# Value projections moved from the first four to the last four slots of an attention stage, and three PSUM banks for the other projections

## The chip, the cores and the metric

The kernel runs on all eight cores of one Trainium2 chip. Each core computes one sequence of the batch, with no exchange between cores. The time of a run is that of the slowest core, in microseconds (us). Three runs of the kernel before took 815.58, 820.90 and 866.47 us, with a median of 820.9.

## The reference, cut to what matters

One encoder layer: an RMS norm, one wide input projection, a state-space branch (`u_a`), an attention branch (`q`, `k`, `v`), gates and an output projection. Two parts of it meet here. The attention has 8 head slots, and each slot has three queries (one per dilation) but one key and one value:

```python
u_a, z_a, q, k, v, z_b, g = jnp.split(proj, SPLITS, axis=-1)
q = rope_partial(rms_norm(q, q_norm_w), pos)      # q: 3 patterns x 8 slots x 64
k = rope_partial(rms_norm(k, k_norm_w), pos)      # v is neither normalised nor rotated
for p_idx, (window, dilation) in enumerate(((128, 1), (512, 4), (2048, 16))):
    o, lse = dilated_band_attention(q[:, :, p_idx], k, v, window, dilation)
...
y_s = bidir_s5(u_a, ...)                          # a scan over the 2048 tokens, both ways
```

## The kernel before, in words

The program is written by hand: five engines, each with its own list of instructions in order, joined by semaphores (`S("name")`, waits by count). After a first part (norm, transposes, first projections, inputs of the scan) two things run side by side, and a last part follows that needs both.

**The scan** is all on GpSimd (POOL): 128 steps, each of three or six small tensor operations (L529), and between them POOL issues the DMAs that copy weights to DRAM scratch in bf16 (`wglu_d`, `wps_d`, `wpa_d`, `wg_d`, `wo_d`, L519 and L526). VectorE finishes the last states of the scan in ten pieces, `late_states(0)` to `late_states(9)`: the first eight stand in its list in every second slot of the last attention stage, so there VectorE waits for the scan; piece 7 is in slot 19.

**The attention** goes by head pairs: four stages, `hp` 0 to 3, of 20 slots and one or two more to drain. The groups of scores are in the order of `GLIST`: four C slots (0 to 3, dilation 16), and then A, B, E, F four times (slots 4 to 19). In each slot:

- TensorE (PE) makes `scores` of the slot into PSUM banks 4 and 5, which it may do only when ScalarE (ACT) has made the exponentials of the slot before (`exp`). ACT makes `exp`, VectorE (DVE) multiplies by the mask, and PE multiplies with the values a slot later (`products`; A and B together in the slot after B).
- In slots 0 to 15 of stages 0 to 2, PE projects one tile of 128 tokens of the next head pair's queries and keys (`proj`, 8 matmuls of 512 columns with the weights `WA`). ACT squares it, DVE reduces, rotates and normalises it (`qbf`, semaphore `qn`), PE transposes it (`turn`, with the identity matrix) and ACT copies it to `QKT`.
- In slots 0 to 3, PE also projects the values of the next head pair: 4 tiles in a slot, 32 matmuls of 128 columns (`values`), all into the one bank 2. ACT copies that bank to `VA` (`v_evac`, semaphore `v_ev`), and the next four tiles wait for that copy.
- After an F slot ACT makes three small instructions on the denominators (`rden`), which stand in its list ahead of the next `exp`.

`proj` uses banks 0 and 1 in turn up to tile 3 and banks 0 to 2 from tile 4 on, when the values are out of bank 2. The last stage projects nothing for attention; it runs the gate projection (`gate`) and `k_group` in its slots.

**SyncE (SP)** carries the value tiles: for each quarter of the tokens two stores from `VA` to DRAM (`vtok`), and, when all eight have landed, 16 loads (L430, L434) that bring them back in the order of dilations 16 and 4. The first `products` that need them are in slot 6 of the stage that uses them. Then SP loads the next pair's `WA`. SP's list is in order as well.

Of the kernel before, what the change touches and what calls it, by code (L numbers as in the profile page):

```python
# [8 lines left out]
BF16 = mybir.dt.bfloat16  # L9
# [150 lines left out]
def build():  # L160
# [10 lines left out]
    ut_d = nc.dram_tensor("ut_d", [128, 8192], BF16).ap()  # L171
    kall_d = nc.dram_tensor("kall_d", [16, 32, 15, 16], BF16).ap()

    wa_d = [nc.dram_tensor("wa_d%d" % i, [128, 8, 5, 128], BF16).ap() for i in range(1, 4)]
    wza_d = nc.dram_tensor("wza_d", [128, 8, 512], BF16).ap()
    wg_d = [nc.dram_tensor("wg_d%d" % i, [128, 8, 512], BF16).ap() for i in range(4)]
    wglu_d = nc.dram_tensor("wglu_d", [128, 4, 1024], BF16).ap()
# [12 lines left out]
    M = Names()  # L190
# [4 lines left out]
    def sb(name, at, shape, dt):  # L195
        return nc.alloc_sbuf_tensor_at(name, shape, dt, offset=at)
# [20 lines left out]
    M.HB = [sb("HB%d" % i, HB_ + 4096 * i, [128, L], BF16) for i in range(4)]  # L217
    M.QKT = [sb("QKT%d" % i, (QK0, QK1)[i], [128, 4, L], BF16) for i in range(2)]
    M.VA = [sb("VA%d" % i, (VA0, VA1)[i], [128, 3, 16, 192], BF16) for i in range(2)]
    M.WA = sb("WA", WA_, [128, 8, 5, 128], BF16)  # L220
    M.sq = [sb("sq%d" % i, TMP + 2048 * i, [128, 8, 64], F32) for i in range(2)]
    M.qbf = [sb("qbf%d" % i, TMP + 4096 + 1024 * i, [128, 8, 64], BF16) for i in range(4)]
    M.rope = sb("s_rope", TMP + 8192, [128, 2, 16, 2, 16], F32)
# [131 lines left out]
    def szb_stored(q):  # L355

        i = q % 7
        return S("d_szb%d" % i if i < 3 else "d_x%d" % (i - 3)), (0 if i < 3 else 64) + 16 * (q // 7 + 1)

    def proj_bank(n):  # L360

        hp, i = divmod(n, 16)
        return (i - 4) % 3 if hp and i >= 4 else n % 2

    def load_wa0(eng, blk):

# [5 lines left out]
    def sync_program():  # L372
# [62 lines left out]

        def load_WA(hp):
            Y.wait_ge(S("pq"), 16 * hp)
            Y.wait_ge(S("v_mm"), 4 * hp)
            Y.wait_ge(S("c_wa%d" % hp), 96 if hp == 3 else 80)
            Y.dma_start(out=M.WA[:], in_=wa_d[hp - 1]).then_inc(S("d_waq"), 16)  # L440

        v_orders(0)
        load_WA(1)
        Y.wait_ge(S("ut"), 8)
        Y.wait_ge(S("utv"), 8)
        Y.dma_start(out=ut_d, in_=M.UT[:].rearrange("p g c -> p (g c)")).then_inc(S("d_ut"), 16)
        for q in range(16):
            Y.wait_ge(S("zb"), q + 1)
            Y.dma_start(out=szb_d[q % 4, :, 512 * (q // 4):512 * (q // 4) + 512], in_=M.szb[q % 7][:]).then_inc(szb_stored(q)[0], 16)
        for hp in range(1, 4):  # L450
            v_orders(hp)
            if hp < 3:
                load_WA(hp + 1)

        def load_za(n):
            if n < 2:
# [6 lines left out]
                Y.wait_ge(S("y_mm"), 16)  # L463
            Y.dma_start(out=M.zal[ZAL[n]][:], in_=za_d[n]).then_inc(S("d_zal%d" % (n % 2) if n < 10 else "d_zall"), 16)

        Y.wait_ge(S("pq"), 64)
        Y.wait_ge(S("v_mm"), 16)
        Y.dma_start(out=M.wza[:], in_=wza_d).then_inc(S("d_wza"), 16)
        Y.wait_ge(S("tr"), 64)
        Y.wait_ge(S("pv"), 48)  # L470
        Y.wait_ge(S("d_ut"), 16)
# [45 lines left out]
    def gpsimd_program():  # L517
# [2 lines left out]

        def store_WA(hp, blk):

            w_in_cols(wa_d[hp - 1][:, :, blk, :], (1024, 1536, 2048, 2560, 3072)[blk] + 128 * hp, 128, "c_wa%d" % hp)

        def rows(dst, name, sem):
            G.dma_start(out=dst, in_=dr[name].rearrange("(kt p) n -> p kt n", p=128)).then_inc(S(sem), 16)  # L526
# [192 lines left out]
    def tensor_program():  # L719
# [11 lines left out]
        def proj(hp, i):  # L731

            n = 16 * hp + i
            if i == 0:
                T.wait_ge(S("d_waq"), 16 * hp) if hp else T.wait_ge(S("wa_cast"), 5)
            if hp and i == 6:
                T.wait_ge(S("v_ev"), 4 * hp + 4)
            elif hp >= 2 and i < 2 or hp and i > 6:
                T.wait_ge(S("qn"), n - 2)
            elif n >= 2:  # L740
                T.wait_ge(S("qn"), n - 1)
            for kt in range(8):
                ins = mm(ps[proj_bank(n)][:], xnT[:, kt, 128 * i:128 * (i + 1)], M.WA[:, kt, 0:4, :], kt == 0, kt == 7)
            ins.then_inc(S("pq"), 1)

        def values(hp, i):

            n = 16 * hp + i
            if i % 4 == 0 and n >= 4:
                T.wait_ge(S("v_ev"), n // 4)  # L750
            if i == 0:
                if hp:
                    T.wait_ge(S("qn"), 16 * hp)
                T.wait_ge(S("d_waq"), 16 * hp) if hp else T.wait_ge(S("wa_cast"), 5)
# [203 lines left out]
        for hp in range(4):  # L958
            for t in range(NG + 1):
                if t < NG:  # L960
                    scores(hp, t)
                if hp < 3:
                    if t < 16:
                        proj(hp + 1, t)
                    if t < 4:
                        for i in range(4 * t, 4 * t + 4):
                            values(hp + 1, i)
                    if 2 <= t < 18:
                        turn(16 * (hp + 1) + t - 2)
# [107 lines left out]
    def scalar_program():  # L1077
# [87 lines left out]
        for i in range(LAG + 18):  # L1165
            if i < 16:
                x_evac(i)
            if i + 3 < 16:
                x_square(i + 3)
            if LAG + 1 <= i < LAG + 17:  # L1170
                norm_log(i - LAG - 1)
            if i + 3 < 16:
                x_log(i + 3)
            if LAG + 1 <= i < LAG + 17:
                norm_exp(i - LAG - 1)
            if i + 3 < 16:
                x_rstd(i + 3)
            if LAG <= i < LAG + 16:
                square(i - LAG)
            if i >= LAG + 2:  # L1180
                qk_evac(i - LAG - 2)
            if i >= LAG + 3 and (i - LAG) % 4 == 3 and i < LAG + 16:
                v_evac((i - LAG) // 4)
            if i >= 19:
                u_evac(ps[4 + (i - 19) % 4], i - 19)
            if i == 17:
                A.wait_ge(S("bb"), 2)
                for k in range(4):
                    A.wait_ge(S("cc_tr"), k + 1)
                    src = ps[4 + k][:].rearrange("p (g c h) -> p g c h", g=16, c=2)  # L1190
                    for gp in range(2):
                        rows = slice(64 * gp, 64 * gp + 64)
                        A.activation(out=M.CT[rows, k // 2, 16 * (k % 2):16 * (k % 2) + 16, :], in_=src[rows, :, gp, :],
                                     func=AF.Copy).then_inc(S("ct"), 1)
            if i == 3:
                A.wait_ge(S("pw_e"), 1)
                A.activation(out=M.pex[:], in_=M.pex[:], func=AF.Exp).then_inc(S("pw_exp"), 1)
                A.wait_ge(S("pw_e"), 2)
                A.preload_act_table_set("trig_and_small")
                A.activation(out=M.pan[:], in_=M.pan[:], func=AF.Sin, scale=TWO_PI).then_inc(S("pw_exp"), 1)  # L1200
                A.preload_act_table_set("natural_log_exp_and_others")
            if i == 5:
                A.wait_ge(S("d_wa0"), 32)
                for blk in (0, 1):
                    A.activation(out=M.WA[:, :, blk, :], in_=M.WAf[:, :, blk, :], func=AF.Copy).then_inc(S("wa_cast"), 1)
        A.preload_act_table_set("silu_and_others")
        for m, (kind, n) in enumerate(EARLY):
            pt = ps[EBANK[kind, n]]
# [49 lines left out]
        for hp in range(4):  # L1258
            for t in range(NG + 2):
# [25 lines left out]
                    A.dma_start(out=za_d[n], in_=M.zas[n % 4][:]).then_inc(S("d_zas%d" % (n % 4)), 16)  # L1285
                if hp < 3:
                    n = 16 * (hp + 1)
                    if 1 <= t < 5:
                        v_evac(4 * (hp + 1) + t - 1)
                    if 1 <= t < 17:  # L1290
                        rstd(n + t - 1)
                    if t < 16:
                        square(n + t)
# [49 lines left out]
    def vector_program():  # L1343
# [103 lines left out]
        for i in range(LAG + 17):  # L1447
            if i >= LAG + 1:
                mean_square(i - LAG - 1)
            if i + 2 < 16:  # L1450
                x_norm(i + 2)
            if i == 0:
                angles_first()
            if i == 1:
                angles_last()
            if i == 3:
                V.wait_ge(S("par_tr"), 2)
                V.tensor_copy(out=M.dT[:], in_=ps[1][0:16, 32:64])
                V.tensor_copy(out=M.bias[:], in_=ps[1][:, 0:24]).then_inc(S("bias"), 1)
            if i in (4, 5):  # L1460
                V.wait_ge(S("par_tr"), i - 1)
                V.tensor_copy(out=M.Braw[:, i - 4].rearrange("p (d a) h -> p d a h", d=2),
                              in_=ps[i - 2][:].rearrange("p (d h a) -> p d a h", d=2, h=16)).then_inc(S("braw"), 1)
            if i == LAG:
                norm_weights()
            if i >= LAG + 1:
                rotate(i - LAG - 1)
                normalise(i - LAG - 1)
            for blk in {5: (2,), 6: (3, 4)}.get(i, ()):
                V.wait_ge(S("d_wa1"), 48)  # L1470
# [215 lines left out]
```

## Time and profile before

| | us |
|---|---|
| three runs | 815.58, 820.90, 866.47 (median 820.9) |
| the profiled execution: its own time | 813.5 |
| its span, slowest core (6) | 812.4 |
| spans of all cores | 800.2 to 812.4 |

The profile is of one execution on its slowest core. Busy shares of the span there: PE 86%, DVE 64%, POOL 53%, ACT 51%. They are averages over parts with different limits; which engine another one waits for is read from the chain of waits and from the timeline, where a row gives the start, the length, the engine, the line, the operation with output and inputs, a count, and in brackets the idle time before it and who ended that. Lines are those of the listing above.

### The profile page before, as it was taken

The page shows a single profiled execution, that of the slowest core. Times are in us where ns is not written, and L with a number is a line of the kernel's source. Part 1 is how long each engine was busy: PE and PEld are TensorE (multiplying, and loading weights), DVE is VectorE, ACT ScalarE, POOL GpSimd, SP SyncE. Part 2 cuts the span into 40 slices and gives each one's busy share as a digit, 9 for nine tenths or more (in the row PEclk, how much of TensorE's full clock was granted, in tenths as well). Part 3 has the DMA queues.
Part 4 walks back from the last instruction along what each step waited for, and adds up shares of the span by engine and source line. Part 5 has one row for each costly group of instructions (what it writes and reads, how often), then busy time and mean ns, then how long its engine had stood idle before and what let it go on. Part 6 is the DMA issues. An engine that isn't in the chain of part 4 may idle for free.

```text
span 812.4 us, 18379 instructions; the slowest of 8 cores (800.2 to 812.4 us)
## 1 busy us (share of the span) xinstructions
PE 695.9 (86%) x5707; PEld 401.1 (49%) x5785; DVE 521.3 (64%) x921; ACT 412.8 (51%) x842; POOL 433.2 (53%) x813
## 2 busy tenths in 40 slices
PE   1555899899897998799969878999998998998986
PEld 1533556545555555555635556556443443444432
DVE  3499689896898689668958866644643443343442
ACT  4688655775687578657854644626321220220220
POOL 0299999997999999999997774000000000000000
PEclk9999999999999999899999997958999999999999
DMA  8939347942843756667832731227802402304204
GB/s 210 261 130 171 36 56 94 228 80 55 109 48 80 109 88 92 120 92 103 126 126 94 123 121 44 79 92 217 340 1 75 134 0 87 121 1 129 79 1 155
DMA packets 108663, 87.45 MB, mean 108 GB/s; under 512 B 78336, under 2 KB 93016, under 8 KB 106712
## 3 DMA queue, kind: packets, MB, share of 16 engines
q1 hardware_dynamic: 80088, 65.27, 29.2%
q0 software_dynamic: 25504, 16.52, 16.6%
q10 hardware_dynamic: 2976, 4.49, 1.7%
q8 instruction: 48, 0.79, 0.4%
q14 instruction: 47, 0.39, 0.2%
HBM read 83.66 MB, written 33.54 MB: 144 GB/s over the span
## 4 chain that ended last, share of the span: by engine, by line
PE 41%; issue 22%; POOL 18%; DVE 8%; DMA 6%; ACT 3%; SPq 2%; DVEq 0%; POOLq 0%; ACTq 0%
PE ps L317 40%; POOL PRD L529 7%; POOL SUM L529 4%; POOL NEWR L529 3%; DMA xin<-x 2%; DMA wg<-wg_d 2%; DVE xnb L1351 2%; POOL SX L529 1%; DVE ps L1345 1%; POOL SUE L529 1%; SPq L394 1%; POOL PRE L529 1%; DMA out<-xres 1%; DMA szr<-szb_d 1%; ACT junk L1082 1%
## 5 line engine op out<-in xcount | busy, mean ns | idle before, releaser
L317 PE MATMUL ps<-WA,xnT 128*128 128x512 bf16 (+1 forms) x987 | 147.6, 299 | 26.9 <-DVE qbf L1345 18.5
L317 PEld LDWEIGHTS ps<-WA,xnT 128*128 128x128 bf16 x1024 | 76.7, 99 | 90.4 <-issue 40.3
L317 PE MATMUL ps<-xnT,wg 128*128 128x512 bf16 x502 | 115.0, 379 | 1.1 <-DMA wg<-wg_d 0.5
L1338 ACT ACTIVATE sga<-ps,bias 128x512 f32<-128x512 f32 x32 | 22.0, 687 | 136.5 <-PE ps L317 136.5
L317 PEld LDWEIGHTS ps<-xnT,wg 128*128 128x128 bf16 x512 | 50.0, 98 | 61.2 <-issue 1.0
L1276 ACT ACTIVATE PT<-ps 128x1024 bf16<-128x1024 f32 (+2 forms) x64 | 61.2, 956 | 36.4 <-PE ps L317 36.4
L317 PE MATMUL ps<-QKT 64*128 64x128 bf16 (+3 forms) x624 | 49.7, 286 | 19.6 <-ACT PT L1276 15.9
L529 POOL TENSOR_TENSOR PRD<-M,NEWR 128x128 f32<-128x128 f32 x127 | 62.8, 494 | 5.6
L317 PE MATMUL ps<-wo,mixT 128*128 128x512 bf16 x252 | 55.7, 379 | 10.9 <-DVE mixT L1345 10.7
L529 POOL TENSOR_TENSOR SUM<-PRD,SX 128x64 f32<-128x64 f32 x128 | 60.9, 476 | 5.7
L1345 DVE TENSOR_TENSOR PT<-PT,s_band 128x1024 bf16<-128x1024 bf16 (+2 forms) x64 | 49.1, 770 | 19.9 <-ACT PT L1276 19.1
L1345 DVE TENSOR_TENSOR m<-ps,sga 128x512 f32<-128x512 f32 x32 | 22.1, 691 | 57.1 <-ACT sga L1338 57.0
L317 PE MATMUL ps<-PT,VA 128*128 128x64 bf16 (+3 forms) x496 | 51.9, 271 | 4.7 <-DVE PT L1345 4.7
L1345 DVE TENSOR_TENSOR xres<-xres,ps 128x512 f32<-128x512 f32 x32 | 21.3, 685 | 53.4 <-DMA xres<-x 32.0
L529 POOL TENSOR_TENSOR NEWR<-SUM,PRD 128x64 f32<-128x64 f32 x128 | 48.6, 380 | 6.6 <-POOL SUM L529 2.1
L1345 DVE TENSOR_TENSOR qbf<-ps,nst 128x512 bf16<-128x512 f32 x64 | 43.8, 684 | 9.7 <-ACT nst L1117 7.1
L1105 ACT ACTIVATE sq<-ps 128x512 f32<-128x512 f32 x64 | 38.2, 597 | 21.0 <-PE ps L317 20.6
L1345 DVE TENSOR_TENSOR ps<-rp 128x128 f32<-128x128 f32 x64 | 43.6, 682 | 6.7
L529 POOL TENSOR_TENSOR SX<-SUE,PRE 128x64 bf16<-128x64 f32 x88 | 47.7, 542 | 0.0
L1358 DVE TENSOR_REDUCE nst<-sq 128x8 f32<-128x512 f32 x64 | 43.3, 677 | 6.6 <-ACT sq L1105 6.1
L317 PEld LDWEIGHTS ps<-wo,mixT 128*128 128x128 bf16 x256 | 24.8, 98 | 41.9 <-issue 12.6
L529 POOL TENSOR_TENSOR PRE<-M,NEWR 128x128 f32<-128x128 f32 x88 | 44.4, 504 | 0.0
(195 smaller groups left out, 1518.3 us busy)
## 6 DMA issues: line engine op xcount, KB each, us to landing
xin<-x SPq DMA_DIRECT2D x16, 512.0 KB, 9.0
xres<-x SPq DMA_DIRECT2D x16, 512.0 KB, 4.1
out<-xres SPq DMA_DIRECT2D x16, 512.0 KB, 4.8
VA<-vtok SPq DMA_DIRECT2D x64, 64.0 KB, 3.8
wg_d<-w_in POOLq DMA_DIRECT2D x4, 1024.0 KB, 11.0
za_d<-zas ACTq DMA_DIRECT2D x16, 256.0 KB, 2.1
zal<-za_d SPq DMA_DIRECT2D x16, 256.0 KB, 4.3
wg<-wg_d SPq DMA_DIRECT2D x4, 1024.0 KB, 15.1
```

Of the source, the lines that this page charges most:

```text
L317: return T.matmul(out, lhsT, rhs, start=start, stop=stop, skip_group_check=True)
L394: Y.dma_start(out=M.wqk[:, k, :], in_=dr[nm].unsqueeze(0).broadcast_to([128, 64])).then_inc(S("d_wqk"), 16)
L529: return G.tensor_tensor(out=out, in0=in0, in1=in1, op=op)
L1082: A.activation(out=M.junk[:], in_=M.xin[i % 4][:], func=AF.Square, accum_out=M.stat[:, i, 0:1]).then_inc(S("x_sq"), 1)
L1105: A.activation(out=M.sq[n % 2][:], in_=ps[proj_bank(n)][:].rearrange("p (b d) -> p b d", b=8), func=AF.Square).then_inc(S("sq"), 1)
L1276: A.activation(out=score_cols(kind, i, probs(hp, t)), in_=score_cols(kind, i, psum[:, 4:6, :]), func=AF.Exp, scale=0.125).then_inc(S("exp" ...
L1338: A.activation(out=M.sga[n % 2][:], in_=pt[:], func=AF.Sigmoid, bias=M.bgate[:, k:k + 1]).then_inc(S(kind), 1)
L1345: return V.tensor_tensor(out=out, in0=in0, in1=in1, op=op)
L1351: V.scalar_tensor_tensor(out=M.xnb[i % 3][:], in0=M.xin[i % 4][:], scalar=M.stat[:, i, 3:4], in1=M.normw[:], op0=ALU.mult, op1=ALU.mult).t ...
L1358: V.tensor_reduce(out=M.nst[n % 4][:, 0, :], in_=M.sq[n % 2][:], op=ALU.add, axis=AX.X).then_inc(S("nst_red"), 1)
```

## The change

Three edits. The value tiles of the next head pair are projected in slots 16 to 19 in place of 0 to 3, and copied out in slots 17 to 20. The value weights get a buffer and a DRAM scratch of their own, `WV`, so that `WA` may be loaded as soon as the 16 query and key tiles are done. And `proj` uses banks 0, 1 and 2 from its first tile on, in stages 0 to 2. In SP's list, `load_WA` of the next pair and the load of `wza` move ahead of the value stores.

```diff
     def proj_bank(n):
         hp, i = divmod(n, 16)
-        return (i - 4) % 3 if hp and i >= 4 else n % 2
+        return i % 3 if hp else i % 2
...
         for hp in range(1, 4):
+            if hp < 3:
+                load_WA(hp + 1)
+            else:
+                Y.wait_ge(S("pq"), 64)
+                Y.wait_ge(S("c_wa3"), 96)
+                Y.dma_start(out=M.wza[:], in_=wza_d).then_inc(S("d_wza"), 16)
             v_orders(hp)
             if hp < 3:
-                load_WA(hp + 1)
+                load_WV(hp + 1)
...
         def proj(hp, i):
-            if hp and i == 6:
-                T.wait_ge(S("v_ev"), 4 * hp + 4)
-            elif hp >= 2 and i < 2 or hp and i > 6:
+            if hp and i == 2:
+                T.wait_ge(S("v_ev"), 4 * hp)
+            elif hp and i >= 3:
                 T.wait_ge(S("qn"), n - 2)
-            elif n >= 2:
+            elif hp and i == 0:
+                T.wait_ge(S("qn"), n)
+            elif n >= 2 and not hp:
                 T.wait_ge(S("qn"), n - 1)
...
         def values(hp, i):
             if i == 0:
                 if hp:
-                    T.wait_ge(S("qn"), 16 * hp)
-                T.wait_ge(S("d_waq"), 16 * hp) if hp else T.wait_ge(S("wa_cast"), 5)
+                    T.wait_ge(S("qn"), 16 * hp + 15)
+                T.wait_ge(S("d_wv"), 16 * hp) if hp else T.wait_ge(S("wa_cast"), 5)
...
                         proj(hp + 1, t)
-                    if t < 4:
-                        for i in range(4 * t, 4 * t + 4):
+                    if 16 <= t < 20:
+                        for i in range(4 * (t - 16), 4 * (t - 16) + 4):
                             values(hp + 1, i)
...
-                    if 1 <= t < 5:
-                        v_evac(4 * (hp + 1) + t - 1)
+                    if 17 <= t < 21:
+                        v_evac(4 * (hp + 1) + t - 17)
```

PE, slot 2 of stage 0 (`QKT_66` scores, `WA` with 512 columns a query and key tile, with 128 columns value tiles); first before, then now, with the semaphores waited for:

```order
L317 MATMUL ps<-QKT_66 128x128 [waits exp]
L317 MATMUL ps<-QKT_66 128x128 x7
L317 MATMUL ps<-WA,xnT 128x512 [waits qn]
L317 MATMUL ps<-WA,xnT 128x512 x7
L317 MATMUL ps<-WA,xnT 128x128 [waits v_ev]
L317 MATMUL ps<-WA,xnT 128x128 x31
```

```order
L319 MATMUL ps<-QKT_66 128x128 [waits exp]
L319 MATMUL ps<-QKT_66 128x128 x7
L319 MATMUL ps<-WA,xnT 128x512 [waits v_ev]
L319 MATMUL ps<-WA,xnT 128x512 x7
L319 MATMUL ps<-s_ident,qbf_74 128x128 [waits qn,qkt]
L319 MATMUL ps<-s_ident,qbf_74 128x128 x3
```

The 32 value matmuls are gone from the slot; the tile of slot 2 is the first in bank 2, and its wait is now for the copies out of that bank, made a stage earlier.

PE, slots 17 and 18 of stage 0 (`s_ident,qbf` a `turn`, `PW,VA` the first `products`, `WV` value tiles); before, then now:

```order
L317 MATMUL ps<-QKT_66 128x192 x2
L317 MATMUL ps<-s_ident,qbf_76 128x128 [waits qn,qkt]
L317 MATMUL ps<-s_ident,qbf_76 128x128 x3
L317 MATMUL ps<-QKT_66 128x64 [waits exp]
L317 MATMUL ps<-QKT_66 128x64
L317 MATMUL ps<-QKT_66 128x128 x2
L317 MATMUL ps<-QKT_66 128x64 x2
L317 MATMUL ps<-QKT_66 128x128 x2
L317 MATMUL ps<-PW,VA_68 128x32 [waits mask,numc,rden]
```

```order
L319 MATMUL ps<-QKT_66 128x192 x2
L319 MATMUL ps<-WV,xnT 128x128 [waits v_ev]
L319 MATMUL ps<-WV,xnT 128x128 x31
L319 MATMUL ps<-s_ident,qbf_77 128x128 [waits qn,qkt]
L319 MATMUL ps<-s_ident,qbf_77 128x128 x3
L319 MATMUL ps<-QKT_66 128x64 [waits exp]
L319 MATMUL ps<-QKT_66 128x64
L319 MATMUL ps<-QKT_66 128x128 x2
L319 MATMUL ps<-QKT_66 128x64 x2
L319 MATMUL ps<-QKT_66 128x128 x2
L319 MATMUL ps<-WV,xnT 128x128 [waits v_ev]
L319 MATMUL ps<-WV,xnT 128x128 x31
```

The value tiles stand between the scores and the `turn` and `products` of a slot, and in slots 17, 18 and 19 they wait for `v_ev`, the copy of the value tiles of the slot before; no query and key tile stands ahead of them here.

ACT, the same slots, now (`PT` an `exp`, `VA` a value copy, `rden` the denominators, `QKT` the copies after a `turn`):

```order
L1267 ACTIVATE rden<-ps 64x512 [waits pv,fin]
L1268 ACTIVATE rden<-ps 64x512
L1270 ACTIVATE rden<-rden 128x512 [waits rden]
L1290 ACTIVATE PT_81<-ps 128x2x448 [waits s_full,pv]
L1152 ACTIVATE VA_69<-ps 128x4x2x64 [waits v_mm,ba]
L1142 ACTIVATE QKT_67<-ps 128x3x128 [waits tr]
L1144 ACTIVATE QKT_67<-ps,kw 128x128
L1290 ACTIVATE PT_82<-ps 128x4x192 [waits s_full,pv]
L1152 ACTIVATE VA_69<-ps 128x4x2x64 [waits v_mm]
```

Each value copy stands behind the `exp` of its slot, and the one of slot 17 behind the denominators as well; before, those rows held no value copy.

## Rows read from the trace of the kernel before

**Rows 1.** The page, part 4: shares of the chain that ended last, by engine.

```profile
PE 41%; issue 22%; POOL 18%; DVE 8%; DMA 6%; ACT 3%; SPq 2%; DVEq 0%; POOLq 0%; ACTq 0%
```

**Rows 2.** Line L529: count, ns min/median/max, first and last start in us.

```profile
L529 POOL TENSOR_TENSOR NEWR<-SUM,PRD x128: 309/320/890, 191.1 to 499.4; 128x64 f32<-128x64 f32 x128
```

**Rows 3.** Timeline of DVE, end of stage 3: start, us, instruction [idle before].

```profile
482.06 1.32 DVE L1345 TENSOR_TENSOR PT<-PT,s_band 128x768 bf16<-128x768 bf16 x2
486.32 0.42 DVE L1540 CAST SX<-NEWR 128x256 bf16<-128x256 f32 x1 [2.94 <-POOL NEWR L529]
```

**Rows 4.** Windows: length, then busy us (count) of each engine, clock, DMA.

```profile
core 6: us, PE busy (x) PEld busy (x) DVE busy (x) ACT busy (x) POOL busy (x), PEclk, DMA share, GB/s
191.47:210.54 19.07, 18.86 (x195) 12.32 (x198) 11.52 (x23) 10.31 (x21) 18.93 (x47) 1.00 0.68 89
269.04:287.46 18.42, 18.26 (x193) 11.94 (x194) 13.07 (x24) 10.36 (x22) 18.25 (x45) 1.00 0.67 101
287.46:329.75 42.29, 38.17 (x419) 24.17 (x423) 38.08 (x74) 34.78 (x81) 42.29 (x99) 1.00 0.68 95
254.70:269.04 14.34, 10.00 (x118) 7.12 (x118) 8.42 (x15) 9.00 (x19) 14.34 (x36) 0.88 0.63 144
329.19:343.84 14.65, 10.69 (x118) 7.72 (x118) 8.92 (x16) 9.00 (x18) 14.55 (x33) 0.77 0.55 123
404.01:417.09 13.08, 7.90 (x114) 5.59 (x112) 8.26 (x14) 8.99 (x18) 13.08 (x34) 1.00 0.22 81
```

**Rows 5.** Timeline of slots 2 to 5 of stage 1, PE and ACT.

```profile
281.59 1.15 PE L317 MATMUL ps<-QKT 64*128 64x128 bf16 x8
283.82 0.59 ACT L1138 ACTIVATE VA<-ps 128x512 bf16<-128x512 f32 x1
284.53 1.80 PEld L317 LDWEIGHTS ps<-WA,xnT 128*128 128x128 bf16 x32 [0.45 <-issue]
286.34 0.39 PE L317 MATMUL ps<-s_ident,qbf 128*128 128x128 bf16 x4
286.66 0.37 PE L317 MATMUL ps<-QKT 64*128 64x192 bf16 x4
...
290.49 1.89 PE L317 MATMUL ps<-WA,xnT 128*128 128x512 bf16 x8 [1.07 <-DVE qbf L1345]
```

**Rows 6.** Timeline of PE, slots 16 to 20 of stage 2.

```profile
404.01 0.40 PE L317 MATMUL ps<-QKT 64*128 64x64 bf16 x6
404.72 1.05 PE L317 MATMUL ps<-PT,VA 128*128 128x64 bf16 x12
...
410.12 0.64 PE L317 MATMUL ps<-PW,VA 128*128 128x32 bf16 x16
...
411.29 0.77 PE L317 MATMUL ps<-PT,VA 128*128 128x64 bf16 x7
...
414.28 0.82 PE L317 MATMUL ps<-PT,VA 128*128 128x64 bf16 x8 [1.01 <-DVE PT L1345]
```

**Rows 7.** Timeline of ACT, slots 16 and 17 of stage 2.

```profile
404.56 1.02 ACT L1276 ACTIVATE PT<-ps 128x1024 bf16<-128x1024 f32 x1 [0.20 <-PE ps L317]
...
406.79 0.59 ACT L1253 ACTIVATE rden<-ps 64x512 f32<-64x512 f32 x1
...
408.62 0.90 ACT L1276 ACTIVATE PT<-ps 128x896 bf16<-128x896 f32 x1
```

**Rows 8.** Timeline of PE, slot 18 of stage 1, its `products` of A and B.

```profile
335.32 1.04 PE L317 MATMUL ps<-PW,VA 128*128 128x32 bf16 x16
...
337.44 1.36 PE L317 MATMUL ps<-PT,VA 128*128 128x64 bf16 x7
```

**Rows 9.** Timeline of SP's queue: the last eight value loads in stages 0 and 1.

```profile
219.75 5.82 SPq L434 DMA_DIRECT2D VA<-vtok  x8
...
304.97 13.37 SPq L434 DMA_DIRECT2D VA<-vtok  x8
```

**Rows 10.** POOL's copy of `wps_d`: chain row; issue row (KB, us to landing).

```profile
274.66 0.70 POOL wps_d L526
...
wps_d<-w_proj_ssm POOLq DMA_DIRECT2D x1, 1024.0 KB, 11.4
```

More of the change, by code:

```diff
@@ L172, in build @@
     kall_d = nc.dram_tensor("kall_d", [16, 32, 15, 16], BF16).ap()
-    wa_d = [nc.dram_tensor("wa_d%d" % i, [128, 8, 5, 128], BF16).ap() for i in range(1, 4)]
+    wa_d = [nc.dram_tensor("wa_d%d" % i, [128, 8, 4, 128], BF16).ap() for i in range(1, 4)]
+    wv_d = [nc.dram_tensor("wv_d%d" % i, [128, 8, 128], BF16).ap() for i in range(1, 4)]
     wza_d = nc.dram_tensor("wza_d", [128, 8, 512], BF16).ap()
@@ L219, in build @@
     M.VA = [sb("VA%d" % i, (VA0, VA1)[i], [128, 3, 16, 192], BF16) for i in range(2)]
-    M.WA = sb("WA", WA_, [128, 8, 5, 128], BF16)
+    M.WA = sb("WA", WA_, [128, 8, 4, 128], BF16)
+    M.WV = sb("WV", WA_ + 8192, [128, 8, 128], BF16)
     M.sq = [sb("sq%d" % i, TMP + 2048 * i, [128, 8, 64], F32) for i in range(2)]
@@ L358, in szb_stored, with wa_block @@
         return S("d_szb%d" % i if i < 3 else "d_x%d" % (i - 3)), (0 if i < 3 else 64) + 16 * (q // 7 + 1)
+    def wa_block(blk):
+        return M.WA[:, :, blk, :] if blk < 4 else M.WV[:]
     def proj_bank(n):
         hp, i = divmod(n, 16)
-        return (i - 4) % 3 if hp and i >= 4 else n % 2
+        return i % 3 if hp else i % 2
     def load_wa0(eng, blk):
@@ L437, in load_WA, with load_WV @@
             Y.wait_ge(S("pq"), 16 * hp)
-            Y.wait_ge(S("v_mm"), 4 * hp)
             Y.wait_ge(S("c_wa%d" % hp), 96 if hp == 3 else 80)
             Y.dma_start(out=M.WA[:], in_=wa_d[hp - 1]).then_inc(S("d_waq"), 16)
+        def load_WV(hp):
+            Y.wait_ge(S("v_mm"), 4 * hp)
+            Y.dma_start(out=M.WV[:], in_=wv_d[hp - 1]).then_inc(S("d_wv"), 16)
         v_orders(0)
         load_WA(1)
+        load_WV(1)
         Y.wait_ge(S("ut"), 8)
@@ L464, in load_za @@
             Y.dma_start(out=M.zal[ZAL[n]][:], in_=za_d[n]).then_inc(S("d_zal%d" % (n % 2) if n < 10 else "d_zall"), 16)
-        Y.wait_ge(S("pq"), 64)
-        Y.wait_ge(S("v_mm"), 16)
-        Y.dma_start(out=M.wza[:], in_=wza_d).then_inc(S("d_wza"), 16)
         Y.wait_ge(S("tr"), 64)
@@ L521, in store_WA @@
         def store_WA(hp, blk):
-            w_in_cols(wa_d[hp - 1][:, :, blk, :], (1024, 1536, 2048, 2560, 3072)[blk] + 128 * hp, 128, "c_wa%d" % hp)
+            w_in_cols(wa_d[hp - 1][:, :, blk, :] if blk < 4 else wv_d[hp - 1], (1024, 1536, 2048, 2560, 3072)[blk] + 128 * hp, 128, "c_wa%d" % hp)
         def rows(dst, name, sem):
@@ L735, in proj @@
                 T.wait_ge(S("d_waq"), 16 * hp) if hp else T.wait_ge(S("wa_cast"), 5)
-            if hp and i == 6:
-                T.wait_ge(S("v_ev"), 4 * hp + 4)
-            elif hp >= 2 and i < 2 or hp and i > 6:
+            if hp and i == 2:
+                T.wait_ge(S("v_ev"), 4 * hp)
+            elif hp and i >= 3:
                 T.wait_ge(S("qn"), n - 2)
-            elif n >= 2:
+            elif hp and i == 0:
+                T.wait_ge(S("qn"), n)
+            elif n >= 2 and not hp:
                 T.wait_ge(S("qn"), n - 1)
             for kt in range(8):
-                ins = mm(ps[proj_bank(n)][:], xnT[:, kt, 128 * i:128 * (i + 1)], M.WA[:, kt, 0:4, :], kt == 0, kt == 7)
+                ins = mm(ps[proj_bank(n)][:], xnT[:, kt, 128 * i:128 * (i + 1)], M.WA[:, kt, :, :], kt == 0, kt == 7)
             ins.then_inc(S("pq"), 1)
@@ L752, in values @@
                 if hp:
-                    T.wait_ge(S("qn"), 16 * hp)
-                T.wait_ge(S("d_waq"), 16 * hp) if hp else T.wait_ge(S("wa_cast"), 5)
+                    T.wait_ge(S("qn"), 16 * hp + 15)
+                T.wait_ge(S("d_wv"), 16 * hp) if hp else T.wait_ge(S("wa_cast"), 5)
             for kt in range(8):
                 ins = mm(ps[2][:, 128 * (i % 4):128 * (i % 4) + 128], xnT[:, kt, 128 * i:128 * (i + 1)],
-                         M.WA[:, kt, 4, :], kt == 0, kt == 7)
+                         M.WV[:, kt, :], kt == 0, kt == 7)
             if i % 4 == 3:
@@ L1204, in scalar_program @@
                 for blk in (0, 1):
-                    A.activation(out=M.WA[:, :, blk, :], in_=M.WAf[:, :, blk, :], func=AF.Copy).then_inc(S("wa_cast"), 1)
+                    A.activation(out=wa_block(blk), in_=M.WAf[:, :, blk, :], func=AF.Copy).then_inc(S("wa_cast"), 1)
         A.preload_act_table_set("silu_and_others")
@@ L1470, in vector_program @@
                 V.wait_ge(S("d_wa1"), 48)
-                V.tensor_copy(out=M.WA[:, :, blk, :], in_=M.WAf[:, :, blk, :]).then_inc(S("wa_cast"), 1)
+                V.tensor_copy(out=wa_block(blk), in_=M.WAf[:, :, blk, :]).then_inc(S("wa_cast"), 1)
         V.wait_ge(S("bb"), 2)
```

## The prediction

> **What bounds the kernel now.** I read the shares of the chain of waits first, then the end of the scan, then the timeline around it. The chain gives POOL 18% of the span [rows 1], far more than any weight copy needs: it runs through the scan, whose 128 steps last from 191.1 to 499.7 us [rows 2], while the attention runs beside it. At the end of stage 3 DVE has its masks done at 483.38 (482.06 + 1.32) and then sits idle for 2.94 us until POOL delivers the states of step 120 [rows 3]. So the attention is not the bound there: it has some 2.9 us in hand, and the scan sets when the last part starts. An attention that gets shorter gains next to nothing, since the first POOL instruction of the scan, and its 128 dependent steps, are not touched. An attention that gets longer by more than 2.9 us moves the end by the rest. This asymmetry decides more than the size of the edits.
>
> Within the attention, the C slots of a stage are PE's: in the 18.42 us of the four C slots of stage 1 PE is busy 18.26, in stage 0 18.86 of 19.07 [rows 4]. The stretch from slot 16 to the first `exp` of the next stage, which I call the tail, is nobody's: 13.08 to 14.65 us, with PE busy for 7.90 to 10.69 of them and ACT for 9.0 [rows 4]. It is a chain: scores, `exp`, mask, `products`, and the denominators ahead of the next `exp`. The change takes PE work out of a stretch that PE limits and puts it into one that a chain limits. The question is whether it fits the holes there.
>
> **C slots: the gain.** A slot with a `turn` lasts from 281.59 to 286.66, 5.07 us, of which the value tiles take 284.53 to the `turn` at 286.34, 1.8 [rows 5]. That leaves 3.27, or 2.95 without the `turn` (286.34 to 286.66). As the upper bound I take the mean of the 12 slots that follow and have no value tiles: 42.29 / 12 = 3.52, where DVE is busy 38.08 of 42.29 and sets the pace [rows 4]. I take 3.2, near the lower end, since C slots have no `products`: 12.8 for four. Against 19.07 in stage 0 and 18.42 in stage 1 (stage 2 was like 1), that is 6.3 + 5.6 + 5.6 = 17.5 us over the three stages; with the bounds 13.6 to 20.5.
>
> **Three banks from the first tile.** Tile 5 waited 1.07 us for the normalisation of an earlier one [rows 5]. At most that, at least nothing (DVE, which sets the pace of these slots, does the same work), in each of three stages: I take 0.5 each, 1.5 together.
>
> **Tail: the cost.** Each group of value tiles goes to bank 2, so that groups 2 to 4 wait for the copy of the group before. ACT makes that copy only after the `exp` of the slot, and that `exp` needs the slot's scores, which PE makes just ahead of the same value tiles. In the C slots the same chain existed (copy 283.82 to 284.41, value tiles from 284.53 [rows 5]), but a query and key tile (1.89 us, the last of [rows 5]) stood between scores and values and hid it. In slots 17 to 19 nothing does, and PE cannot go on to the `turn` or the `products` that are queued behind.
>
> I lay the tail out from the durations of stage 2, whose clock was 1.00 [rows 4], with 0 at the scores of slot 16. Scores 0.4, then value group 1 from 0.5 to 2.35 (1.85: 1.80 of weight loads and the last matmul), `turn` to 2.7, `products` of F (1.05 [rows 6]) to 3.75, scores of slot 17 to 4.1. ACT's denominators need those `products`; from their start to the next `exp` it is 408.62 - 406.79 = 1.83 [rows 7], so the `exp` runs 5.7 to 6.6 and the copy (0.59 [rows 5]) to 7.1. Group 2 runs 7.2 to 9.05: PE has waited 3.1 us. Then `turn` and scores of slot 18 to 9.9, ACT's two copies to `QKT` and `exp` to 11.1, copy to 11.6, group 3 from 11.7 to 13.55, `products` of A and B 1.94 (410.12 to 411.29 + 0.77 [rows 6]) to 15.45, scores of slot 19 to 15.9, `exp` to 16.9, copy to 17.4, group 4 from 17.5 to 19.35, `products` of E and F, 0.8 each [rows 6], to 20.9; 0.2 and 1.83 later the next stage's first `exp` starts, at 22.9. The tail was 13.08. That is 9.8 us more: 7.4 of value tiles and 6.5 of waits, less some 4 of the 5.18 us that PE was idle before (13.08 - 7.90). Three tails cost 29.4. In stages 0 and 1 the tail was longer because the granted clock fell to 0.88 and 0.77 on average; I assume that such dips cost what they did.
>
> The lower bound is a tail in which the values fill PE's idle time first: 4.34, 3.96 and 5.18 us [rows 4] of 7.4, so 8.7 added over three tails. The upper bound is a tail at the lower of the clock's two levels, priced below.
>
> **Other edits.** The `WV` buffer adds three small loads on SP behind the value loads, not needed before the next tail: nothing. `load_WA` moves ahead of the value stores and loads the same weights: nothing, unless it delays the stores; it is issued after tile 15, before the first value copy. `wza` comes earlier, nobody waits for it. The value stores and loads move some 60 us nearer to their use: in front of slot 6 there are four C slots (12.8), A and B (at 3.5) and 2.9 from the last copy in the tail, 22.7 us. Uncontended, the last eight loads took 5.82 us to issue [rows 9], so 16 take some 12, plus stores and landings of a few us each. It fits, if nothing gets in between (second rival).
>
> **Sum.** Attention: +29.4 - 17.5 - 1.5 = +10.4 us; less the 2.9 in hand, **+7.5 us** at the end. On the profiled execution (813.5) that is 821. That execution lies 2.1 under the lowest of the three runs and 7.4 under their median; I add 3 and predict **824 us**, a change that this kernel's measurement can hardly tell (it can tell about 2%, 16 us).
>
> **Rivals.**
>
> *The values fit into the holes, not slower (0.18).* By the lower bound the attention changes by 8.7 - 17.5 - 1.5 = -10 us. Then the scan still ends at 499.7 and the kernel at 813.5, 816 as a median. For it: PE's idle 4 to 5 us in each tail. Against it: the wait on `v_ev` stands in the list. It decides wherever the three stages together come out under +2.9.
>
> *Value loads late in stage 1 (0.16).* POOL's copy of `wps_d` is issued at 274.66 and takes 11.4 us [rows 10], just when the loads of the second head pair would now run. Beside such a copy eight loads took 13.37 us to issue, not 5.82 [rows 9]. PE would wait at slot 6 for up to 7.6 us more: 824 + 7.6 = 832. For it: the place; against it: some margin in the 22.7 us, and the other two stages meet fewer copies. The Trainium skill, "DMA: Bandwidth & Descriptors", section "SWDGE vs HWDGE vs iDMA", has each DMA engine take turns between the queues of software and hardware descriptors. By that rule alone the loads would keep half the rate, 11.6 us for eight, and the wait would be 5.8, so 830; the trace has them below half the rate (13.37), so I keep the price.
>
> *Half clock in the tails (0.11).* In slot 18 of stage 1, after idle PE time, A and B took 335.32 to 338.80, 3.48 us against 1.94 [rows 6, 8], a factor of 1.8. If the three waits of the new tail do that each time, groups 2 to 4 take 4.4 us more, A and B 1.5, E 0.6: 6.5 for each stage, 19.5, less 2.8 for the dips of stages 0 and 1 that are in the sum already (14.34 and 14.65 against 13.08): 824 + 16.7 = 841. The Trainium skill, "TensorE: Matmul & The Clock Gate", section "HAM oscillation — how this bites in real kernels", tells of loops that wait in every round and start each round at the low clock; by that rule this rival would be the forecast. The trace has both: clock 0.77 in one tail, 1.00 in another with more idle time [rows 4], so it gets a chance and not the lead.
>
> *Faster (0.03):* only if the scan itself got shorter by over 10 us, for which no row speaks.
>
> **Chances and range.** Forecast 0.52, rivals 0.18, 0.16, 0.11, 0.03. The range takes in the first rival at its lower side and the half clock in two or three of the tails: 813 to 842. Against 820.9, faster by over 2% is under 804.5: 0.03. Slower by over 2% is over 837.3: most of the half clock, some of the late loads with long tails: 0.19. Between them 0.78.
>
> **What would show it.** In the profile after: C slots of about 3.2 us; tails of 22 to 24 us, with PE idle about 3, 1.8 and 1.6 us ahead of the `WV` tiles of slots 17 to 19, released by ACT's value copy; the wait of DVE for POOL at the last states of stage 3 gone, with the last part starting some 7 us later; the scan ending near 500 as before. Wrong, if the tails stay under 17 us, if PE waits at slot 6 for a DMA, or if the scan moves.

## The result

The changed kernel takes **857.2 us** (median, four runs, 854.8 to 907.1) against 821.9 for the kernel before: ratio 1.0466, 95% interval 1.0417 to 1.0514. The forecast was 824 with a range to 842; the sign was the forecast's, the size was not. An execution counts as slow when one die is over 1% longer than the other at a lower clock, or when it is over 1.5% above the fastest of its kernel, and ratios leave such executions out, among them the 907.1 here, seven of the ten in experiment 2 and all five in experiment 5, for which no ratio is given.

The profiled execution took 857.5 us, on its slowest core (4) a span of 856.5. Spans of the other cores run from 821.3 (core 7) to 851.6. From the first `exp` of stage 0 to the end of the last of stage 3 the attention lasted 293.2 us before and 331.0 now (mean of the eight cores' traces), while the stretch ahead of it (190.6 and 190.6) and the last part behind it (322.7 and 320.6) stayed. So all of the 35 us lie in the attention.

The chain that ended last, by engine and by line, after (before: [rows 1]):

```profile
PE 64%; DVE 8%; ACT 7%; issue 7%; SPq 6%; DMA 6%; ACTq 1%; DVEq 0%
PE ps L319 64%; SPq L439 2%; SPq L435 2%; ACT PT L1290 2%; DMA VA<-vtok 2%; DVE xnb L1365 2%; DMA vtok<-VA 1%; DMA xin<-x 1%; SPq L399 1%; DVE ps L1359 1%; DVE nst L1372 1%; DVE qbf L1359 1%; ACT VA L1152 1%; ACT rden L1268 1%; ACT rden L1267 1%
```

POOL's 18% are gone, and L435, L439 and `VA<-vtok`, the value loads and their landing, have come in. The scan is no longer what the attention waits for. The wait has turned round, as POOL's row of the list of waits says (who waited for whom, us in total, times, the longest):

```profile
POOL NEWR L541 <- DVE SX L1359: 32.6, 2, 31.4
```

POOL's scan now stands 31.4 us for the late states that DVE makes in stage 3, since stage 3 starts so late (461.5 us on this core; 417.1 in the trace before): by the listing, from step 104 on every fourth step waits for one of them (`late_x`), as it writes into a buffer that DVE must have read first. So the scan did move: it ends at 532.7, not near 500.

The windows of after: four C slots of stage 1, slot 6 of stages 1 and 2 with some us around it, then the three tails from the `exp` of slot 16 or, the last, from its scores (columns as in [rows 4]):

```profile
core 4: us, PE busy (x) PEld busy (x) DVE busy (x) ACT busy (x) POOL busy (x), PEclk, DMA share, GB/s
279.66:291.10 11.44, 11.05 (x68) 5.08 (x68) 10.73 (x21) 8.81 (x19) 11.39 (x25) 1.00 0.87 120
296.30:312.30 16.00, 5.15 (x59) 3.83 (x59) 4.59 (x11) 2.62 (x8) 16.00 (x44) 0.68 0.82 117
386.20:403.80 17.60, 5.05 (x58) 3.77 (x58) 4.57 (x11) 2.48 (x7) 17.51 (x50) 0.63 0.88 148
254.25:279.71 25.46, 18.33 (x238) 16.13 (x240) 8.92 (x15) 10.84 (x21) 25.37 (x66) 0.87 0.66 108
344.56:369.47 24.91, 18.21 (x238) 15.97 (x236) 7.99 (x14) 10.83 (x21) 24.80 (x63) 0.79 0.65 117
435.88:461.48 25.60, 18.14 (x242) 15.94 (x240) 7.93 (x14) 11.19 (x22) 13.92 (x33) 0.80 0.25 63
```

Four C slots now last 11.4 us, not 18.4 [rows 4]; tails 25 to 26, not 13 to 14.7. And at slot 6 PE works for 5 of 16 and of 17.6 us. What it waits for stands in PE's timeline, stages 1 and 2:

```profile
308.18 1.01 PE L319 MATMUL ps<-PW,VA 128*128 128x32 bf16 x16 [10.65 <-DMA VA<-vtok]
...
399.74 1.01 PE L319 MATMUL ps<-PW,VA 128*128 128x32 bf16 x16 [12.41 <-DMA VA<-vtok]
```

That is 23.1 us on this core, in two places that had no wait before. The other seven cores have 8.5 to 30.6; the mean of all is 23.4. The value loads that PE waits for, and POOL's copies of the same stretch (start, time of issue):

```profile
282.26 10.94 SPq L435 DMA_DIRECT2D VA<-vtok  x8
293.24 11.75 SPq L439 DMA_DIRECT2D VA<-vtok  x8
...
280.42 0.70 POOL L538 DMA_DIRECT2D wps_d<-w_proj_ssm  x1
...
294.57 0.70 POOL L538 DMA_DIRECT2D wpa_d<-w_proj_attn  x1
```

Sixteen loads took 22.8 us to issue. Two copies lie right on them, where the prediction had looked at one. In stage 2 it is the copy of `wo_d` (2 MB, issued at 382.00) that lies on the loads, which took from 374.57 to 392.37 to issue.

The tail of stage 2 on PE, the value groups of slots 17 to 19:

```profile
442.80 3.57 PE L319 MATMUL ps<-WV,xnT 128*128 128x128 bf16 x32 [3.22 <-ACT VA L1152]
...
448.98 3.42 PE L319 MATMUL ps<-WV,xnT 128*128 128x128 bf16 x32 [1.72 <-ACT VA L1152]
...
456.22 1.95 PE L319 MATMUL ps<-WV,xnT 128*128 128x128 bf16 x32 [1.60 <-ACT VA L1152]
```

The three waits are 3.22, 1.72 and 1.60 us, forecast 3.1, 1.8 and 1.6. But two of the three groups last 3.5 us, not 1.95, in a window whose mean granted clock is 0.80: they ran mostly at the lower of the clock's two levels.

### The profile page after: what moved, and what is told of

It is laid out like the page before. It is cut to its first block, busy times and chain, and to the rows that moved or that the text cites. A ratio compares the mean times of both kernels' runs of the same rounds, so it can differ in the third digit from the quotient of the medians.

```text
span 856.5 us, 18385 instructions; the slowest of 8 cores (821.3 to 856.5 us)
## 1 busy us (share of the span) xinstructions
PE 707.9 (83%) x5713; PEld 410.2 (48%) x5785; DVE 515.2 (60%) x921; ACT 413.7 (48%) x842; POOL 427.9 (50%) x813
## 4 chain that ended last, share of the span: by engine, by line
PE 64%; DVE 8%; ACT 7%; issue 7%; SPq 6%; DMA 6%; ACTq 1%; DVEq 0%
PE ps L319 64%; SPq L439 2%; SPq L435 2%; ACT PT L1290 2%; DMA VA<-vtok 2%; DVE xnb L1365 2%; DMA vtok<-VA 1%; DMA xin<-x 1%; SPq L399 1%; DVE ps L1359 1%; DVE nst L1372 1%; DVE qbf L1359 1%; ACT VA L1152 1%; ACT rden L1268 1%; ACT rden L1267 1%
## 5 line engine op out<-in xcount | busy, mean ns | idle before, releaser
L319 PE MATMUL ps<-WA,xnT 128*128 128x512 bf16 x481 | 117.5, 386 | 22.7 <-DVE qbf L1359 13.2
L319 PEld LDWEIGHTS ps<-WA,xnT 128*128 128x128 bf16 x512 | 46.2, 99 | 77.7 <-issue 32.3
L319 PE MATMUL ps<-QKT 64*128 64x128 bf16 (+3 forms) x624 | 49.7, 286 | 15.7 <-ACT PT L1290 11.4
L541 POOL TENSOR_TENSOR SUM<-PRD,SX 128x64 f32<-128x64 f32 x128 | 58.9, 460 | 5.7
L319 PE MATMUL ps<-WV,xnT 128*128 128x128 bf16 x512 | 41.7, 250 | 20.2 <-ACT VA L1152 19.6
L1359 DVE TENSOR_TENSOR xres<-xres,ps 128x512 f32<-128x512 f32 x32 | 21.3, 686 | 53.9 <-DMA xres<-x 30.6
L319 PEld LDWEIGHTS ps<-WV,xnT 128*128 128x128 bf16 x512 | 38.4, 114 | 26.6 <-issue 22.9
```

The source lines that it names most:

```text
L319: return T.matmul(out, lhsT, rhs, start=start, stop=stop, skip_group_check=True)
L541: return G.tensor_tensor(out=out, in0=in0, in1=in1, op=op)
L1359: return V.tensor_tensor(out=out, in0=in0, in1=in1, op=op)
```

## Experiments

Theory: the loss is the wait at slot 6, because POOL's copies slow the value loads; the tails and C slots come out about as forecast. Rivals: the loads are late by themselves; the low clock in the tails is the larger part; something else in the change costs.

**1. The change, with POOL's copies at other scan steps**

```
-  wza_d at k == 3; store_WA(3) at 7, 11, 15, 19, 23; wglu_d 27; wps_d 32
+  wza_d at k == 2; store_WA(3) at 5, 7, 9, 11, 13;   wglu_d 15; wps_d 19
   wpa_d at k == 37
-  wg_d at 43, 50, 57, 64; wo_d 71
+  wg_d at 41, 45, 67, 71; wo_d 75
```

> The changed kernel, but POOL issues its weight copies at other scan steps (2, 5 to 13, 15, 19, then 37, 41, 45, then 67, 71, 75), so that none runs while the value loads of a tail run. Theory 1, the value loads are slowed by these copies: PE's waits for VA at slot 6 of stages 1 and 2, 23.1 us together in the profile of the change, go below 2 us, and the time falls from 857 by 21 to 26, to 831 to 836. Rival, the loads are slow by themselves (24 small transfers behind each other on SP, started only after the tail): the waits stay over 8 us each and the time stays within 850 to 860. Second rival, the low clock in the long tails is the larger part: the waits shrink, but the time stays above 845.

Measured: 827.1 us, ratio 1.0086 (1.0039 to 1.0132), a little under the 831 to 836 of the theory. No core of the eight has a wait for `VA` any more; what PE's idle time ahead of the instructions that touch `VA` ended with, on the slowest core:

```profile
  PE ps L319: 6.6, 3
  issue: 3.3, 7
  DVE PT L1359: 1.8, 1
```

And the same sixteen loads issue in 9.0 us:

```profile
276.74 4.62 SPq L435 DMA_DIRECT2D VA<-vtok  x8
281.40 4.36 SPq L439 DMA_DIRECT2D VA<-vtok  x8
```

So the loads are not late by themselves, and 30 of the 35 us go when the copies are moved. The attention lasts 302.8 us (mean of cores), 28.2 less than in the change: 23.4 of waits, and tails that are 4.9 shorter in sum (72.2 against 77.1 on the slowest cores), at a clock of 0.93 instead of 0.79 to 0.87. PE's waits ahead of the value groups are the same as in the change (3.22, 1.72 and 1.60 us), yet on this core only one group of each tail is slow (3.21, 2.67 and 2.88 us), not two. Why is not shown.

**2. The change, with the value groups of a tail over three banks**

```
+    def value_bank(n):
+        hp, q = divmod(n, 4)
+        return (2, 0, 1, 2)[q] if hp else 2
...
-                ins = mm(ps[2][:, 128 * (i % 4):...
+                ins = mm(ps[value_bank(n // 4)][:, 128 * (i % 4):...
```

> The changed kernel, but the four value groups of a tail go to banks 2, 0, 1, 2, so that no group waits for ACT's copy of the group before (groups 2 and 3 have a bank that the projections have left, group 4 waits for the copy of group 1). Weight copies as in the change. Theory 1: PE's three waits in a tail (3.2, 1.7 and 1.6 us) go, tails fall from 25 to about 18, so three tails give 20 us; but in stages 1 and 2 the loads still run beside POOL's copies, whose place is fixed by the scan, so part of it comes back as a longer wait at slot 6: 840 to 851. Rival, clock: a tail without waits also keeps the high clock and gives more, 835 or less. Rival, the tail is set by the chain of exp, masks and products and not by the banks: tails stay over 23 and the time stays at 852 to 860.

Measured: ten executions between 817.6 and 846.6, median 837.4, between the theory's 840 to 851 and the 835 or less of the rival on the clock (ratio 1.0033, 0.9978 to 1.0088). The tails fell to 15.7 to 16.9 us on the slowest core, at clock 1.00 in all three:

```profile
core 7: us, PE busy (x) PEld busy (x) DVE busy (x) ACT busy (x) POOL busy (x), PEclk, DMA share, GB/s
247.71:264.58 16.87, 15.31 (x239) 13.10 (x240) 9.05 (x16) 10.83 (x20) 16.87 (x40) 1.00 0.62 111
341.73:357.56 15.83, 15.27 (x239) 12.92 (x236) 8.65 (x14) 10.72 (x20) 15.83 (x42) 1.00 1.00 155
437.73:453.45 15.72, 14.20 (x234) 12.35 (x230) 7.55 (x14) 10.72 (x21) 7.73 (x17) 1.00 0.38 95
```

That is some 9 us for each tail, more than the 6.5 of waits: the lower clock went with them. Then the same core gave back 49.0 us at slot 6 (22.86 in stage 1):

```profile
305.20 1.01 PE L319 MATMUL ps<-PW,VA 128*128 128x32 bf16 x16 [22.86 <-DMA VA<-vtok]
```

Loads that start earlier gain little if three copies lie upon them: these sixteen took from 264.51 to 299.98 to issue, 17.8 us earlier than the change at their start and 5.0 at their end. Cores differ in it, from 5.9 us of waits to 49.0 (mean 26.2; in the change 23.4). That the executions differ by the same is likely, but only one of them has a trace.

How the two kinds of traffic share, part 3 of the same view for 12 us of this stretch (278 to 290; queue, packets, MB, share of 16 engines), and for the 12.5 us of the loads without a copy in experiment 1 (276.7 to 289.2, part of the `WV` load in it):

```profile
q0 software_dynamic: 511, 1.03, 83.9%
q1 hardware_dynamic: 1121, 0.14, 9.4%
```

```profile
q1 hardware_dynamic: 8557, 1.26, 60.6%
```

Beside this copy (`wps_d`) SP's queue moved 0.14 MB, alone 1.26 in nearly the same time: a ninth. The copy's packets are of 2 KB (1.03 MB / 511), the loads' of 125 bytes. The trace of the kernel before has loads beside copies with smaller packets: beside `wg_d` (305.5 to 315; 923 packets, 0.95 MB, so 1 KB) they moved 0.25 MB in 9.5 us, about a quarter of the rate alone, and beside `wa_d` (220.3 to 223; 915 packets, 0.23 MB, so 250 bytes) 0.21 MB in 2.7 us, about three quarters.

**3. Both: copies moved and three value banks**

> Both edits: copies moved and value groups over three banks. Theory 1: no wait at slot 6, tails of about 18 us, so the attention is about as long as in the kernel before or some us shorter, the scan ends near 500 again, and the time is that of the kernel before, 814 to 826. Rival, something else in the change costs (the order of loads on SP, the longer weight buffer, the low clock): the time stays above 830 although the waits are gone.

Measured: 818.0 us, ratio 0.9995 (0.9953 to 1.0037). The attention lasts 288.9 us (mean), 4.3 less than in the kernel before, and the rival (over 830) falls. But one part of the expectation missed: all eight cores still wait for `VA` once, 1.2 to 5.4 us (mean 3.4), now in stage 3. The copy of `wo_d` (issued at 393.77, some 22 us to landing) lies on the value stores of that stage there, which took 15.68 us to issue instead of 7.79 in the stage before. In experiment 7 this wait is 2.0 to 7.4 us. The time stays, as DVE now waits for the scan earlier and longer (before: 0.28, 0.28 and 2.94 at the last three states, the last in [rows 3]):

```profile
435.31 0.43 DVE L1562 CAST SX<-NEWR 128x256 bf16<-128x256 f32 x1 [5.06 <-POOL NEWR L545]
...
473.56 0.43 DVE L1562 CAST SX<-NEWR 128x256 bf16<-128x256 f32 x1 [2.94 <-POOL NEWR L545]
481.00 0.42 DVE L1562 CAST SX<-NEWR 128x256 bf16<-128x256 f32 x1 [1.84 <-POOL NEWR L545]
488.51 0.42 DVE L1562 CAST SX<-NEWR 128x256 bf16<-128x256 f32 x1 [2.93 <-POOL NEWR L545]
```

**4. Control: the kernel before with the copies moved alike**

> The kernel before with the weight copies at the scan steps of the first experiment. Theory 1: in the kernel before nobody waits for the value loads at slot 6, so moving the copies gives nothing: 815 to 826, same. Rival, the copies also slow the kernel before (by DVE, the stores or the scan itself): it changes by more than 8 us in one direction.

Measured: 816.1 us, ratio 0.9935 (0.9899 to 0.9970). Within the 8 us, so the gain of experiment 1 is one of the change's own wait. A gain of 0.65% is there, whose cause I did not find; the scan lasts 307.1 us instead of 308.4 (mean of cores).

**5. Experiment 1, with two copies put back beside the loads of stage 1**

```
-            if k == 19:          # wps_d
+            if k == 29:
-            if k == 37:          # wpa_d
+            if k == 33:
```

> The first experiment (copies moved, values of a tail through one bank) with two copies put back beside the value loads of stage 1 alone: wps_d at scan step 29, wpa_d at step 33, about where POOL issued them in the change. Theory 1, PE's wait at slot 6 follows the copies: stage 1 waits 10 to 15 us for VA again, stages 0 and 2 stay without a wait, and the time rises from 827 by the same, to 836 to 842. Rival, the copies alone do not do it (the loads are late for their own count, or because of the low clock before them): no wait over 5 us, 822 to 831.

Measured: 865.1 us (844.4 to 870.5), 38 above experiment 1: the direction of the theory and three times its size. The trace is of the shortest of these executions. In it all eight cores wait in stage 1 again, 3.06 to 8.22 us, under the 10 to 15 expected, and six of them in stage 2 too, up to 12.85, where nothing had been put back and no wait was expected. These waits are 10.8 of the 15.0 us by which the attention is longer than in experiment 1 (means of cores). What the longer executions lost beyond that has no trace. The slowest core:

```profile
302.77 1.01 PE L319 MATMUL ps<-PW,VA 128*128 128x32 bf16 x16 [3.06 <-DMA VA<-vtok]
...
395.53 1.01 PE L319 MATMUL ps<-PW,VA 128*128 128x32 bf16 x16 [11.90 <-DMA VA<-vtok]
```

The loads of stage 2 and the copies, in this kernel:

```profile
365.62 6.42 SPq L435 DMA_DIRECT2D VA<-vtok  x8
372.08 14.12 SPq L439 DMA_DIRECT2D VA<-vtok  x8
...
370.72 0.84 POOL L531 DMA_DIRECT2D wg_d<-w_in  x1
381.17 0.84 POOL L531 DMA_DIRECT2D wg_d<-w_in  x1
```

In experiment 1, on its slowest core, these loads ran from 353.86 to 362.93 and the copy of `wg_d` was issued at 371.64. Here they came 12 us later (7 of these already at the loads of stage 1, where SP waited 5.0 us for the stores to land, 1.4 in experiment 1; 3.06 by PE's wait). The copies, tied to the scan, did not come later, and so the loads of the next stage met the next copies. The eight cores bear it out: the four whose first `products` of slot 6 in stage 1 started after 300 us waited 5.1 to 12.9 us in stage 2, the four that started them before 298 at most 0.9. One delay makes the next one: this is what I had left out of the expectation.

**6. Experiment 3 with the projections on two banks in slots 0 to 3**

```
-        return i % 3 if hp else i % 2
+        return (i - 4) % 3 if hp and i >= 4 else i % 2
```

(with the value groups on banks 0, 1, 0, 2 and the waits that follow from it)

> The third experiment (copies moved, value groups over three banks) with one part of the change undone: the first four projection tiles of a stage use two banks, as in the kernel before, so that only the removal of the value tiles shortens the C slots. Read from the slots, not from the time, which the scan sets in both (814 to 826). Theory 1, the third bank matters little: C slots of 2.9 to 3.2 us and 11.4 to 12.4 for the four, as with three banks (11.4 to 11.9). Rival, the third bank carries a good part of the gain: 13 us or more for the four slots.

Measured in one execution: the four C slots took 11.52 and 11.80 us in stages 1 and 2, against 11.46 and 11.46 with three banks; the time was 819.8. The third bank gives 0.1 to 0.3 us a stage on this core; on the other seven it lies between -0.3 and 0.7, but for one stage of one core with 3.1. (Stage 0 is not read: its first slot took over 4 us in both.)

**7. Experiment 3 with the late states two slots later**

```
-                if hp == 3 and 5 <= t < 20 and t % 2 == 1:
-                    late_states((t - 5) // 2)
+                if hp == 3 and 7 <= t < 20 and t % 2 == 1:
+                    late_states((t - 7) // 2)
...
-            elif kind == "gelu" and n in (2, 6):
-                late_states(8 if n == 2 else 9)
+            elif kind == "gelu" and n in (2, 4, 6):
+                late_states(6 + n // 2)
```

> The third experiment with DVE's late states of the scan two slots later in stage 3 (slots 7, 9, ... 19, and three of them in the last part), since DVE waits for the scan at each of them there (first states at 435.2, 8 us after their slot could start). Theory: the attention is now some 10 us shorter than the scan allows, and this takes up to 8 us of it off the end: 808 to 815, faster than both kernels by 0.5 to 1.2%. Rival, the end of the scan itself binds the last part (its states are needed at once there), so the gain is under 2 us: 815 to 820.

Measured: **809.1 us, ratio 0.9893 (0.9850 to 0.9935)**, less than both kernels: 1.1% less than the kernel before, clear of its interval, though below the 2% from which a run is called faster. Slot 19 now holds piece 6 of the states, at 482.22, where experiment 3 had piece 7 at 488.51, so that stage 3 ends some 6 us sooner, and the first four pieces wait for nothing:

```profile
438.52 0.41 DVE L1562 CAST SX<-NEWR 128x256 bf16<-128x256 f32 x1
...
474.68 0.44 DVE L1562 CAST SX<-NEWR 128x256 bf16<-128x256 f32 x1 [1.38 <-POOL NEWR L545]
482.22 0.43 DVE L1562 CAST SX<-NEWR 128x256 bf16<-128x256 f32 x1 [2.94 <-POOL NEWR L545]
```

Spans of the eight cores fell by 6.2 us on average (806.2 to 800.0).

**8. Control: the kernel before with the copies moved and the states later**

> The kernel before with the copies of the fourth experiment and the late states two slots later as well. Theory: the attention there has only 2.9 us in hand against the scan, so the later states give 0 to 3 us on the 816 of the fourth experiment: 812 to 817, and the seventh experiment is ahead of it by 2 to 5 us. Rival, all that the value tiles in the tail are worth is lost in the last part, and this kernel is as fast as the seventh experiment or faster.

Measured: 813.7 us, ratio 0.9947 (0.9913 to 0.9980), not told apart from experiment 4. So the later states pay where the attention has been made shorter, and the change with its value tiles in the tail is worth some 4 us of the 10 in experiment 7 (809.1 against 813.7), in a kernel with three more edits: loads of two stages clear of the copies, three banks for the groups, and a scan that is not waited for so early. The two intervals overlap a little, so the size is a rough one, and no run has the later states with only some of the other edits.

## Why the prediction failed

**The step that failed: "It fits, if nothing gets in between."** The prediction laid 22.7 us of time ahead of slot 6 against some 12 of loads and put the wait at nothing. Experiment 1 shows that this is right where nothing lies between (no wait on any core). In the change copies did, two in stage 1 and one in stage 2: 23.4 us of waits on the mean core. Two of the three signs of being wrong that the prediction named came true: PE waits at slot 6 for a DMA, and the scan moves.

**The rival that named it was priced at a third.** "Value loads late in stage 1" had the place and the mechanism, and 7.6 us. It took one copy, `wps_d`, in one stage, and a factor from [rows 9], 13.37 against 5.82, for eight loads. Four things were wrong. Neither of these rows is what it was taken for: a copy of `wa_d` (issued at 217.73, packets of 250 bytes) ran beside the 5.82 us, called uncontended, and beside the 13.37 ran `wg_d`, with packets half as large as those of `wps_d`; alone, eight loads took 4.36 us (experiment 1). The other stages do meet copies: by the kernel's list of steps one comes at every fourth to seventh step from 23 to 71, and a stage is some 30 steps long. While such a copy runs the loads do not go at half speed but at about a ninth (experiment 2), so that the end of the copies, more than the count of loads, sets the wait. And a wait moves the next stage against the copies, which stay tied to the scan (experiment 5). What I had from the Trainium skill, "DMA: Bandwidth & Descriptors", section "SWDGE vs HWDGE vs iDMA", I turned into a half of the rate. Its section "Queues, rings and completion order" says that the turns go by packets. The trace agrees in its direction: the larger the copy's packets (250 bytes, 1 KB, 2 KB), the less the loads moved beside it (three quarters, a quarter, a ninth). It does not show turns of one packet each, with 1121 small packets beside 511 of sixteen times the size.

**Tail: right as a chain, short by the clock.** Forecast +29.4 us for three tails. On the slowest core they measured 26.0, 25.5 and 25.6 from the scores of slot 16 on, 35.0 more than the 42.1 of [rows 4]. The three waits of PE were right to some 0.1 us. In experiment 1, where PE does not stand at slot 6, the same three tails measured 72.2, +30.1. The remaining 4.9 are the low clock, with two slow groups in a tail of these cores instead of one: the half-clock rival (forecast 16.7) was there in part. By the Trainium skill, "TensorE: Matmul & The Clock Gate", section "HAM oscillation — how this bites in real kernels", waits that recur start each round at the low clock. The trace agrees in part: over the 24 tails of the eight cores the group was slow behind the 3.2 us wait in 19, behind the 1.7 us in all 24 and behind the 1.6 us in one; in experiment 1, with the same waits, in 17, 16 and none. With the waits gone, 2 of the 96 groups of experiment 2 were slow.

**C slots: gain too small.** Forecast 12.8 us for four, bounds 13.6 to 20.5 for the sum saved. Measured 11.96, 11.45 and 11.46, so 21.0 saved in three stages, third bank included (forecast 17.5 and 1.5). The upper bound, 3.52, came from slots with `products`, which C slots do not have; the lower one, 2.95, was the answer. The third bank is worth 0.1 to 0.3 a stage (experiment 6), not 0.5.

**The balance and the scan.** Without the waits tails and C slots give 30.1 - 20.8 = +9.3, the mean core's attention +9.6 and the time +7.8 in experiment 1; forecast +10.4 and, less 2.9 in hand, +7.5. So tails 0.7 us dearer and C slots 1.8 us cheaper than forecast partly cancelled. The time's interval there runs from 3.2 to 10.8 us, so its nearness to the forecast proves little; that 4.3 us of shorter attention gained nothing in experiment 3 speaks for the margin against the scan [rows 3]. That "the scan itself is not touched" holds in experiment 1, where POOL waits for no late state, and fails in the change, where it waits 31.4 us for one.

**Chances.** The forecast's sum was conditional on free loads; 0.52 for it and 0.16 for the rival were the wrong way round: for the rival it is enough that a core's loads meet a copy in one of three stages.

## What to carry to other kernels

A transfer that is moved nearer to its use has lost the slack that hid its slow cases. List every other transfer of the window it will now run in, in every round of the loop, before its time is called covered. If the foreign transfers are tied to another engine's clock, a delay shifts the window into the next of them, so a price worked out for one place can be far too low. And where an attention that gets shorter gives nothing, look for the instruction of the in-order engine that waits for the other work, and move it later.

## What the runs showed of the hardware

- Beside a copy issued by POOL with packets of 2 KB the loads of SP's queue (packets of 125 bytes) got 9.4% of the DMA engines' time against 83.9%, and 0.14 MB in 12 us; alone they moved 1.26 MB in 12.5. Beside copies with packets of 1 KB and of 250 bytes they moved 0.25 MB in 9.5 us and 0.21 MB in 2.7.
- Waits of 3.2 and 1.7 us on PE between short pieces of work went with a slow group behind them (3.57 and 3.42 us against 1.95 in stage 2 of the change) in 19 and 24 of the change's 24 tails and in 17 and 16 of experiment 1's; a wait of 1.6 us did in one of the 48. Without these waits (experiment 2) 2 of 96 groups were slow, and on the slowest core the granted clock of each whole tail was 1.00, with 15.7 to 16.9 us instead of about 25.
